# Eight plain half products for the first two pairs of each up projection

## The diff under test

The first two pairs of each layer (`NPL = 2`) are done as eight plain half products: no sums of weight blocks, four weight operands instead of seven, four additions instead of seven. Products that add up stay in one PSUM bank, so there are six banks of results. In pair 0 the four products on the first half of the rows come first, and the matmuls for the norm's scale move behind the fifth. Pair 1 has operand slots of its own (4, 5, 6 and 2). GpSimd's sums begin with pair 2; those that it made for pair 0 during the output projection are dropped. The orders of work of ScalarE and VectorE around it follow. Left out of the diff are the changed counts of some waits.

```diff
--- before.py
+++ after.py
@@ -277,9 +277,38 @@
             return 7 * m + j + 1
+        NPL = 2
+        def plain(m):
+            return m % NPR < NPL
+        def plain_slot(m, j):
+            return (j, (4, 5, 6, 2)[j])[m % NPR]
+        def copy_count(m):
+            return m + 1 + NPL * (m // NPR) + min(m % NPR + 1, NPL)
+        def sums_ahead(m):
+            return 4 * (m - NPL * (m // NPR) - min(m % NPR, NPL))
+        def plain_weights(m, j):
+            raw = RAW[m % 2]
+            return (raw[:, 0:KH, P:2 * P], raw[:, 0:KH, 0:P], raw[:, KH:KT, P:2 * P], raw[:, KH:KT, 0:P])[j]
+        PLAIN_SUMS = [("n2t2", "n2t1", 2, 3, 1), ("n2t1", "n2t1", 4, 4, 4), ("n1t2", "n1t1", 3, 5, 1), ("n1t1", "n1t1", 5, 7, 1)]
+        def ff_tile(m, n):
+            return FF[m % 2][1 - n if m % NPR == 0 else n]
         def ff_part(m, name):
-            t = FF[m % 2][int(name[1]) - 1]
+            t = ff_tile(m, int(name[1]) - 1)
             return t[:, 0:TH] if name[3] == "1" else t[:, TH:T]
...
@@ -643,21 +673,20 @@
             def make_sums(L):
                 for m in range(NPR * L, NPR * (L + 1)):
-                    if m % NPR == 1:
+                    if plain(m):
                         continue
                     a11, a12 = half_weights(m, 0), half_weights(m, 3)
                     a21, a22 = half_weights(m, 4), half_weights(m, 5)
                     pool.wait_ge(S[f"s_in{m % 2}"], 16 * (m // 2 + 1))
-                    if m % NPR:
-                        pool.wait_ge(S["s_set"], 4 * m)
+                    if sums_ahead(m):
+                        pool.wait_ge(S["s_set"], sums_ahead(m))
+                    if not plain(m - 1):
                         pool.wait_ge(S["sw_low"], low_ready(m - 1, 2))
                     g.tensor_tensor(SA[:], a21, a22, ALU.add).then_inc(S["s_set"], 1)
-                    pool.wait_ge(S["s_set"], 4 * m + 1)
+                    pool.wait_ge(S["s_set"], sums_ahead(m) + 1)
                     g.tensor_tensor(SB[:], SA[:], a11, ALU.subtract).then_inc(S["s_set"], 1)
                     g.tensor_tensor(a21, a11, a21, ALU.subtract).then_inc(S["s_set"], 1)
-                    if m % NPR == 0:
-                        continue
-                    pool.wait_ge(S["s_set"], 4 * m + 2)
+                    pool.wait_ge(S["s_set"], sums_ahead(m) + 2)
                     pool.wait_ge(S["sw_low"], low_ready(m, 3))
                     g.tensor_tensor(a12, a12, SB[:], ALU.subtract).then_inc(S["s_set"], 1)
...
+                    high(1)
+                    A(TMP[:, u, :], X[:, i, :], ACT.Square).then_inc(S["squared"], 1)
                     act.wait_ge(S["t_set"], t_count(z, i) - 1)
-                    high(0)
-                    sum_copy(m)
-                    high(1)
+                    plain_copy(m, 0)
                     high(2)
-                    A(TMP[:, u, :], X[:, i, :], ACT.Square).then_inc(S["squared"], 1)
-                    half_high(m, 4)
+                    high(3)
                     act.wait_ge(S["t_set"], t_count(z, i))
-                    high(3)
-                    half_high(m, 5)
                     high(4)
                 return body
             def slot_free(eng, m, j):
-                if m % NPR > 0:
+                if m % NPR == 1:
+                    eng.wait_ge(S["prod_done"], 7 * (m - 1) + (3, 3, 4, 7, 1, 1, 1)[j])
+                elif m % NPR == NPL:
+                    eng.wait_ge(S["prod_done"], 7 * (m - 1) + (1, 1, 7, 1, 3, 3, 4)[j])
+                elif m % NPR > 0:
                     eng.wait_ge(S["prod_done"], 7 * (m - 1) + j + 1)
                 elif j < 4:
                     eng.wait_ge(S["out_read"], m // NPR + 1)
...
                 slot_free(act, m, j)
                 A(WSH[j][:], half_weights(m, j), ACT.Copy).then_inc(S["sw_high"], 1)
+            def plain_high(m, j):
+                act.wait_ge(S[f"s_in{m % 2}"], 16 * (m // 2 + 1))
+                w = plain_slot(m, j)
+                slot_free(act, m, w)
+                A(WSH[w][:], plain_weights(m, j), ACT.Copy).then_inc(S["sw_high"], 4 if j == 3 else 1)
+            def plain_copy(m, i):
+                act.wait_ge(S["prod_done"], 7 * m + 1 + i)
+                if i == 1:
+                    act.wait_ge(S["sum_step"], (2 + 2 * (m // NPR)) * KT)
+                A(ff_part(m, ("n2t1", "n1t1")[i]), product_bank(m, i)[:, 0:TH], ACT.Copy).then_inc(S["c_copied"], 1)
             def sum_copy(m):
...
@@ -839,13 +885,21 @@
                 for p in range(PPG * grp, PPG * (grp + 1)):
                     m = NPR * L + p
                     if p == 0:
-                        half_high(m, 6)
+                        plain_copy(m, 1)
+                        plain_high(m + 1, 0)
+                        plain_high(m + 1, 1)
+                        root(1 + 2 * L)
+                        plain_high(m + 1, 2)
+                        plain_high(m + 1, 3)
+                        continue
+                    if p == 1:
+                        ff_square(m - 1, 1)
+                        plain_copy(m, 0)
                         half_high(m + 1, 0)
-                        root(1 + 2 * L)
-                        for j in range(1, 3):
-                            half_high(m + 1, j)
-                        sum_copy(m + 1)
-                        for j in range(3, 6):
+                        half_high(m + 1, 1)
+                        plain_copy(m, 1)
+                        ff_square(m - 1, 0)
+                        for j in range(2, 6):
                             half_high(m + 1, j)
                         continue
                     more = p % PPG < PPG - 1
...
@@ -1298,22 +1358,12 @@
                         dve.wait_ge(S["op_high"], op_count(z, i) + 1)
                         V.tensor_tensor(K2L[:, k, 2:5, :], G2[:, k, 2:5, :], K2H[:, k, 2:5, :].bitcast(F32), ALU.subtract).then_inc(S["norm_low"], 1)
                         return
-                    m = NPR * (z // 2)
-
-                    def low(n):
-                        e = LAST_ORDER[n]
-                        dve.wait_ge(S["op_high"], op_count(z, i) + n)
-                        V.tensor_tensor(K2L[:, k, e, :], G2[:, k, e, :], K2H[:, k, e, :].bitcast(F32), ALU.subtract).then_inc(S["norm_low"], 1)
-
                     low(0)
                     low(1)
-                    half_low(m, 3)
+                    plain_low(NPR * (z // 2), 3)
+                    add_square(z, i)
                     low(2)
-                    make_sum(m, 3)
-                    add_square(z, i)
-                    half_low(m, 4)
                     low(3)
-                    half_low(m, 5)
                     low(4)
                 return body
...
                 V.tensor_tensor(WSL[j][:], half_weights(m, j), WSH[j][:].bitcast(F32), ALU.subtract).then_inc(S["sw_low"], 1)
+            def plain_low(m, j):
+                dve.wait_ge(S["sw_high"], 7 * m + j + 1)
+                w = plain_slot(m, j)
+                V.tensor_tensor(WSL[w][:], plain_weights(m, j), WSH[w][:].bitcast(F32), ALU.subtract).then_inc(S["sw_low"], 4 if j == 3 else 1)
+            def plain_sum(m, i):
+                out, base, j, done, step = PLAIN_SUMS[i]
+                dve.wait_ge(S["prod_done"], 7 * m + done)
+                if i % 2 == 0:
+                    dve.wait_ge(S["c_copied"], copy_count(m) - 1 + i // 2)
+                else:
+                    dve.wait_ge(S["c_sum"], 7 * m + (1 if i == 1 else 6))
+                V.tensor_tensor(ff_part(m, out), ff_part(m, base), product_bank(m, j)[:, 0:TH], ALU.add).then_inc(S["c_sum"], step)
             def ff_sum(m, i):
                 out, base, j, sign = SUMS[i]
                 dve.wait_ge(S["prod_done"], 7 * m + j + 1)
...
-                V.tensor_tensor(ffL[:, i, :], FF[m % 2][n], ffH[:, i, :].bitcast(F32), ALU.subtract).then_inc(S["ff_low"], 1)
+                V.tensor_tensor(ffL[:, i, :], ff_tile(m, n), ffH[:, i, :].bitcast(F32), ALU.subtract).then_inc(S["ff_low"], 1)
             def up_pairs(L, grp, g):
                 for p in range(PPG * grp, PPG * (grp + 1)):
                     m = NPR * L + p
                     if p == 0:
-                        half_low(m, 6)
-                        ff_sum(m, 0)
-                        make_sum(m + 1, 0)
-                        ff_sum(m, 1)
-                        half_low(m + 1, 0)
-                        make_sum(m + 1, 1)
-                        ff_sum(m, 2)
-                        ff_sum(m, 3)
-                        half_low(m + 1, 1)
-                        ff_sum(m, 4)
-                        ff_sum(m, 5)
-                        half_low(m + 1, 2)
-                        make_sum(m + 1, 2)
-                        half_low(m + 1, 3)
+                        plain_low(m + 1, 0)
+                        plain_low(m + 1, 1)
+                        plain_sum(m, 0)
+                        plain_low(m + 1, 2)
+                        plain_sum(m, 1)
```

(149 more changed lines are left out.)

## The computation

```python
for layer in range(DEPTH):                      # DEPTH = 2
    h = rms_norm(x, g_mix[layer])
    ...
    x = x + mix                                 # mix ends in a 1024x1024 output projection
    h = rms_norm(x, g_mlp[layer])
    x = x + jnp.square(jax.nn.relu(h @ w_up[layer])) @ w_down[layer]   # 1024x4096, 4096x1024
y = rms_norm(x, g_final)
```

## Where the time went without the edit

| | |
|---|---|
| median of 3 runs | 1541.67 us (1539.53 to 1543.45) |
| profiled execution | 1543.37 us, span 1541.4 us |
| PE busy | 1460.9 us (95%) |
| DVE busy | 968.8 us (63%) |
| ACT busy | 609.8 us (40%) |
| POOL busy | 260.1 us (17%) |
| weight low part, 128x512 (L1338) | x160, mean 891 ns |
| weight low part, 128x1024 (L1211) | x124, mean 1331 ns |
| weight sum on POOL (L654, L662) | mean 1764 ns, 1359 ns |
| DVE at 397 to 410 us, by the timeline: weight low half or sum of 128x512, addition of a product (128x288) | 0.69 us, 0.45 us |
| the four matmuls of the norm's scale on PE (397.60 us) | 1.21 us |

### Its profile

One profiled execution on the slowest core, in us unless ns is written; L12 is line 12 of the kernel. 1 busy time (PEld: TensorE's weight loads), 2 busy tenths in 40 slices (PEclk: granted clock), 3 DMA queues, 4 the chain that ended last, 5 costly groups with the idle time before them and its releaser, 6 DMA issues.

```text
span 1541.4 us, 30360 instructions
## 1 busy us (share of the span) xinstructions
PE 1460.9 (95%) x11646; PEld 1357.6 (88%) x11646; DVE 968.8 (63%) x1564; ACT 609.8 (40%) x1000; POOL 260.1 (17%) x241
## 2 busy tenths in 40 slices
PE   6999998889999999999999899998998999999996
PEld 6999865559989999999999777776898999999996
DVE  5553464447983956839543356676599577485864
ACT  3210253324642534425321265666464243252442
POOL 4400100001230513303000011100104133131300
PEclk9999999989999999999999899999999999999998
DMA  6321567753233232321252355775323223232212
GB/s 181 101 73 42 156 194 237 237 178 102 83 96 96 81 98 69 102 90 55 69 165 82 123 151 171 214 212 161 109 88 110 82 83 96 68 110 82 69 55 75
DMA packets 207894, 179.16 MB, mean 116 GB/s; under 512 B 9428, under 2 KB 171800, under 8 KB 207770
## 3 DMA queue, kind: packets, MB, share of 16 engines
q1 hardware_dynamic: 204234, 172.29, 37.9%
q0 software_dynamic: 3536, 5.20, 1.1%
HBM read 170.20 MB, written 7.26 MB: 115 GB/s over the span
## 4 chain that ended last, share of the span: by engine, by line
PE 78%; DVE 9%; SPq 4%; issue 3%; ACT 3%; DMA 2%; DVEq 0%; POOL 0%; ACTq 0%
PE BP L2019 34%; PE BP L2076 9%; PE BP L2030 6%; PE BD L2076 5%; PE BU L2372 3%; PE BU L2076 3%; PE BK L2076 2%; PE BP L2082 2%; PE BK L2245 2%; PE BD L2351 2%; DVE WSL L1338 2%; PE BD L2325 1%; DVE PP L1675 1%; SPq L522 1%; SPq L501 1%
## 5 line engine op out<-in xcount | busy, mean ns | idle before, releaser
L736 ACT ACTIVATE WH<-WR 128x1024 fp32r<-128x1024 f32 x101 | 106.6, 1056 | 309.4 <-PE BP L2019 288.2
L1211 DVE TENSOR_TENSOR WL<-WR,WH 128x1024 fp32r<-128x1024 f32 x124 | 164.9, 1331 | 35.0 <-ACT WH L726 17.1
L1238 DVE TENSOR_TENSOR X<-BP,X 128x288 f32<-128x288 f32 (+1 forms) x156 | 64.2, 453 | 184.8 <-PE BP L2019 155.5
L2019 PE MATMUL BP<-ffH,WH 128*128 128x288 f32 x768 | 164.3, 295 | 0.0
L2019 PE MATMUL BP<-ffL,WH 128*128 128x288 f32 x768 | 164.2, 294 | 0.0
L2019 PE MATMUL BP<-ffH,WL 128*128 128x288 f32 x768 | 163.1, 293 | 0.0
L1338 DVE TENSOR_TENSOR WSL<-RAW,WSH 128x512 fp32r<-128x512 f32 x160 | 141.5, 891 | 11.8 <-ACT WSH L820 11.8
L2019 PE MATMUL BP<-HH,WH 128*128 128x288 f32 x608 | 131.3, 297 | 2.9 <-DVE WL L1211 2.9
L2019 PE MATMUL BP<-HH,WL 128*128 128x288 f32 x608 | 130.1, 296 | 0.0
L2019 PE MATMUL BP<-HL,WH 128*128 128x288 f32 x608 | 130.1, 296 | 0.0
L820 ACT ACTIVATE WSH<-RAW 128x512 fp32r<-128x512 f32 x160 | 96.6, 623 | 68.8 <-POOL RAW L662 23.2
(11 more groups left out here) (441 smaller groups left out, 3745.6 us busy)
## 6 DMA issues: line engine op xcount, KB each, us to landing
RAW<-in_w_up_dram SPq DMA_DIRECT2D x32, 1024.0 KB, 5.4
WR<-in_w_down_dram SPq DMA_DIRECT2D x64, 512.0 KB, 3.9
KR<-in_cache_fox_k_dram SPq DMA_DIRECT2D x64, 256.0 KB, 3.0
KR<-in_cache_sb_k_dram SPq DMA_DIRECT2D x64, 256.0 KB, 2.8
VR<-in_cache_fox_v_dram SPq DMA_DIRECT2D x60, 256.0 KB, 3.1
VR<-in_cache_sb_v_dram SPq DMA_DIRECT2D x60, 256.0 KB, 3.2
WR<-in_w_in_odd_dram SPq DMA_DIRECT2D x24, 512.0 KB, 4.1
WR<-in_w_in_even_dram SPq DMA_DIRECT2D x20, 512.0 KB, 4.0
```

The costliest lines, as they stand in the source:

```text
L736: A(WH[1 - u][:], WR[1 - u][:], ACT.Copy).then_inc(S["w_high"], 1)
L1211: V.tensor_tensor(WL[u][:], WR[u][:], WH[u][:].bitcast(F32), ALU.subtract).then_inc(S["w_low"], 1)
L1238: last = V.tensor_tensor(x, B[(2 * u if bank is None else bank) + h][:, 0:TH], x, ALU.add)
L2019: last = M(B[b + h][:, 0:TH], w[w0][:, k, :], x[:, k, h * TH:(h + 1) * TH], start=(k == 0 and n == 0), stop=(k == KT - 1 and n == 2))
```

## A guess before measuring

The prediction took a chain between VectorE and TensorE to hold the kernel where the change acts. Its terms, 3.2 − 5.5 − 1.0 = −3.3 us per layer, twice −6.6 us, gave 1535.0 us, range 1531 to 1540.

## On the chip

Run time stayed within half a per cent, down by 0.21%.

The median went from 1541.89 us to 1538.95 us (20 runs each); the ratio is 0.9979 with an interval of 0.9969 to 0.9989. That is some 3 us faster (1.7 to 4.8), where 6.6 us were forecast. The profiled execution took 1539.51 us.

The account below looks back on a forecast made before the run.

Parts of the forecast that it names:

- 3.2 us for two more half products: Up projection's first group: the two products added per layer cost 3.2 us a layer, all on TensorE's path.
- 5.5 us of removed waiting: First group of the up projection: of some 7 us of waiting per layer, 1.5 us stays and 5.5 us goes.
- 1.0 us from the dropped early GpSimd sums: Output projection: without GpSimd sums slowing a low half that TensorE waits for, about 1 us a layer is saved.
- VectorE's backlog when pair 2 starts should then be gone: Start of pair 2: about 9 us less VectorE issue per layer and pair 0's early products leave no VectorE work piled up.
- the forecast's 7 us of waiting: First up product to next group's first down chunk: first group carries 8.1 us that is no product, some 7 us waiting.
- The rival in the prediction: Pairs 2 and 3: GpSimd slowing VectorE causes over 5 us of waits a layer; about 1543 us, or 1546; no own chance.
- 1.5 us of waiting for pairs 2 and 3 together: Pairs 2 and 3: 1.5 us of the 7 us waiting stays, as these pairs and their GpSimd sums are unchanged.

## Afterwards

### Why the prediction was wrong in its size

**The gain was under half of the forecast, and by the traces it did not come from the plain products.** The forecast added three terms per layer: 3.2 us for two more half products, 5.5 us of removed waiting in the first group of the up projection, 1.0 us from the dropped early GpSimd sums. The first and the third hold. The second was mis-sized: 3.1 us of waiting went, not 5.5, as the added 3.2 us left the stretch all but unchanged. The way from the first product to the first down chunk, 51.63 us before, took 51.67 us after; the eight-product pairs paid for themselves and no more. That the measured 1538.95 us lies in the forecast range of 1531 to 1540 us is the width of the range and does not bear the mechanism out.

**The main cause:** most of the operands of pair 2 were not made before pair 1 had ended, as the slot of one of them was held until then, so VectorE's work still piled up behind pair 1, and TensorE waited for it around pair 3. With two operand slots exchanged and VectorE's order changed, so that this work starts earlier, the same stretch took 48.85 us, 2.8 us less a layer.

**What was gained: the early sums.** Before, GpSimd made sums for pair 0 while VectorE made the low part of a weight tile of the output projection; that operation took 2.18 us and TensorE waited 1.25 us for it. Without the sums it took 1.22 us and the wait was 0.29 us. The first of those sums in the kernel before, and the low part in the kernel after:

```profile
362.53 1.28 POOL L654 TENSOR_TENSOR SA<-RAW 128x512 f32<-128x512 f32 x1 [162.92 <-DMA RAW<-in_w_up_dram]
```

```profile
362.62 1.22 DVE L1265 TENSOR_TENSOR WL<-WR,WH 128x1024 fp32r<-128x1024 f32 x1 [0.20 <-ACT WH L765]
```

The wait shrank by 0.96 us in the first layer and by 0.91 us in the second, together 1.9 us of the measured 3 us (interval 1.7 to 4.8). Where the other 1 us comes from is not shown; the stages outside scatter by more than that. With three such sums put back into the changed kernel the low part took 2.04 us again, the wait was 1.10 and 1.12 us in the two layers, and the rest of the stage kept its 51.66 us. The whole time of that kernel, 1538.2 us, lies within its scatter of the changed one and nearer to it than to the kernel before, so this attribution rests on the traces.

**The step that failed: "VectorE's backlog when pair 2 starts should then be gone".** The work did shrink, as forecast, VectorE stood idle for 8.6 of the 26.6 us of pairs 0 and 1, and the wait of 1.21 us ahead of pair 2 went. But most of the work on pair 2's operands could not move into that idle time. Pair 1 has slots 4, 5, 6 and 2, which keeps it clear of pair 0; the forecast did not ask who needs them next. Its last operand sits in slot 2 until its last matmul, and pair 2's third operand goes into that slot. By the waits in the diff, the operands behind it in ScalarE's list go into slots that came free earlier; they came behind it all the same, from 416.80 us on. The timelines of the kernel after show it, ScalarE first, then GpSimd, then VectorE:

```profile
416.26 0.63 ACT L852 ACTIVATE WSH<-SB 128x512 fp32r<-128x512 f32 x1 [7.88 <-PE BP L2165]
```

```profile
419.53 1.62 POOL L691 TENSOR_TENSOR RAW<-RAW,SB 128x512 f32<-128x512 f32 x1 [14.94 <-DVE WSL L1388]
421.28 1.60 POOL L685 TENSOR_TENSOR SA<-RAW 128x512 f32<-128x512 f32 x1
```

```profile
416.93 0.69 DVE L1388 TENSOR_TENSOR WSL<-SB,WSH 128x512 fp32r<-128x512 f32 x1 [1.86 <-ACT WSH L852]
417.54 0.45 DVE L1404 TENSOR_TENSOR SQS<-SQS,BP 128x288 f32<-128x288 f32 x1
418.02 0.76 DVE L1421 SCALAR_TENSOR_TENSOR SQS<-SQS,R 128x576 f32<-128x576 f32 x1
418.70 4.73 DVE L1388 TENSOR_TENSOR WSL<-RAW,WSH 128x512 fp32r<-128x512 f32 x4
423.35 1.86 DVE L1427 TENSOR_TENSOR ffL<-R,ffH 128x576 fp32r<-128x576 f32 x1
425.24 1.74 DVE L1427 TENSOR_TENSOR ffL<-SQS,ffH 128x576 fp32r<-128x576 f32 x1
426.91 0.68 DVE L1388 TENSOR_TENSOR WSL<-RAW,WSH 128x512 fp32r<-128x512 f32 x1
```

ScalarE stands still for 7.88 us until pair 1 ends and then makes the high parts of pair 2's operands one behind the other. VectorE makes one low half, then pair 1's last addition and scaling, then four low halves, the last of which needs a GpSimd sum that in turn waited for the first of the four; the low half that opens pair 3 comes at 426.91 us, and TensorE starts that pair at 427.74 after a wait of 0.45 us. From 418.70 us to the end of the low half that TensorE waits for in pair 3, at 437.69 us, VectorE is busy for 18.68 of 18.99 us, and TensorE's wait of 1.36 us there lasts until that end.

Part of the forecast's 7 us of waiting was out of the plain products' reach from the start: 0.9 us of it lies behind the first down chunk. From there to the first whole down unit the first group took 13.63 us before and 13.64 us after, where the second group takes 12.69.

**The run that shows the main cause:** with pair 1's last two operands in each other's slots, so that slot 2 comes free after pair 1's fourth finished result, and with pair 2's low halves ahead of pair 1's last additions, the same stretch took 48.85 us in both layers, 2.8 us less, and TensorE did not wait once in it; the kernel took 1533.09 us, ratio 0.9948 to the kernel before (0.9931 to 0.9965). That is a little more than the 2.4 us a layer by which the forecast had missed (5.5 less 3.1). The timelines of that kernel, ScalarE, GpSimd and VectorE again:

```profile
413.03 0.63 ACT L852 ACTIVATE WSH<-SB 128x512 fp32r<-128x512 f32 x1 [4.70 <-PE BU L2165]
```

```profile
415.99 1.60 POOL L691 TENSOR_TENSOR RAW<-RAW,SB 128x512 f32<-128x512 f32 x1 [11.39 <-DVE WSL L1388]
```

```profile
414.19 0.69 DVE L1388 TENSOR_TENSOR WSL<-SB,WSH 128x512 fp32r<-128x512 f32 x1
...
415.16 2.98 DVE L1388 TENSOR_TENSOR WSL<-RAW,WSH 128x512 fp32r<-128x512 f32 x3
...
424.03 0.68 DVE L1388 TENSOR_TENSOR WSL<-RAW,WSH 128x512 fp32r<-128x512 f32 x1
```

Pair 0 starts at 389.53 us here and at 389.59 in the change; the work for pair 2 and the opening of pair 3 stand about 3 us earlier. The slots alone brought 1.3 us a layer (50.35 us), VectorE's order alone 0.15 us (51.53 us), one run each: the slot holds the operands back, and only when it is free does the order matter. Neither alone is the whole cause.

**The rival in the prediction** said that the waits of pairs 2 and 3 come from GpSimd slowing VectorE there, not from the backlog, and gave 1543 us or more, with only some 1.5 us of waiting removed. The time did not come out there, and 3.1 us of waiting went, but the mechanism is real: with the weight sums of pairs 3 and 4 cut to 16 of 512 columns the stretch took 49.13 us, 2.5 us less. It is not an alternative to the backlog, it is part of its length; the forecast, which left 1.5 us of waiting for pairs 2 and 3 together, put that part too low. Moving a 1.22 us split of down weights from pair 2 into pair 1's idle time took 1.6 us off too (50.07 us). Each of the three edits, the slots with the order, the small sums and the moved split, is enough to remove most of the waits, because each shortens the one all but gapless VectorE chain from pair 1's end or starts it earlier; how the 2.8 us divides among them is not a question with one answer. The exchange of slots with the new order removed all of it while GpSimd's sums and the split stayed.

### What to carry to other kernels

When a change takes work off the engine that holds the path, ask what the next stage's work waits for before counting the freed time: here 8.6 us of VectorE's time came free, and a buffer that two stages share, held until the last matmul, kept most of pair 2's work from using it. A buffer named as a stage's own is to be checked against the stage behind as well as against the one ahead; give the operand that is used last the buffer that the next stage needs last. And put what does not depend on a stage's end ahead of what does, in the in-order list of the engine that is short of time.

### What the runs showed of the hardware

VectorE operations with both inputs in SBUF became longer by about 0.6 to 1.1 us beside a GpSimd sum that was already running: a 128x512 low half took 1.78 us in place of 0.69, a 128x576 one 1.86 in place of 0.75, a 128x1024 one 2.18 in place of 1.22. With the sums of pairs 3 and 4 cut to 16 columns, the same 128x512 low half took 0.68 us. It went the other way too: where a 128x1024 low part and a sum began within 0.01 us of each other, the low part kept its 1.22 us and the sum took 2.37 us, where the same sum took 1.29 us with VectorE all but idle. An addition that reads PSUM and SBUF kept its 0.44 us while GpSimd worked:

```profile
431.33 1.22 DVE L1265 TENSOR_TENSOR WL<-WR,WH 128x1024 fp32r<-128x1024 f32 x1
432.46 1.78 DVE L1388 TENSOR_TENSOR WSL<-RAW,WSH 128x512 fp32r<-128x512 f32 x1
434.17 0.44 DVE L1414 TENSOR_TENSOR TMP<-TMP,BU 128x288 f32<-128x288 f32 x1
```

```profile
431.32 2.37 POOL L685 TENSOR_TENSOR SA<-RAW 128x512 f32<-128x512 f32 x1
433.77 1.62 POOL L687 TENSOR_TENSOR SB<-SA,RAW 128x512 f32<-128x512 f32 x1
```

The Trainium skill, page "SBUF — State Buffer", section "Who interferes with whom", says that a VectorE instruction with two SBUF inputs contends with a GpSimd instruction that reads SBUF, and that one with at most one SBUF input, outside the two-port performance modes, does not. The traces agree on both, with 1.78 against 0.69 us and with the unchanged 0.44 us. Three sums of GpSimd, 5.2 us of its time (1.28, 2.15 and 1.81), thus cost the path about 1 us a layer in a stage where VectorE was not full (busy for 7.65 of the 10.50 us ahead of them). The sums for pairs 2, 3 and 4 made some 7 us of the chain behind pair 1, as an estimate from these differences (some 2 in the four low halves, 1.1 and 1.0 in the two of the activations, 1.1, 1.1 and 0.6 in pair 3); cutting those of pairs 3 and 4 short gave back 2.5 us of the stretch.
